# The first expert's rows by an indirect transfer, the last expert's sums and the end rearranged, tile sizes in steps of 64 bytes

**Profiler page.** One profiled execution on the slowest core, in us unless ns is written; L12 is line 12 of the kernel. 1 busy time (PEld: TensorE's weight loads), 2 busy tenths in 40 slices (PEclk: granted clock), 3 DMA queues, 4 the chain that ended last, 5 costly groups with the idle time before them and its releaser, 6 DMA issues.

```text
span 1412.7 us, 19574 instructions
## 1 busy us (share of the span) xinstructions
PE 1324.0 (94%) x6317; PEld 1037.9 (73%) x6317; DVE 1042.9 (74%) x1439; ACT 879.2 (62%) x1347; POOL 33.1 (2%) x53
## 2 busy tenths in 40 slices
PE   4999889999989998689999999999999999999994
PEld 1876667677768867568877787788788777877873
DVE  5644654444455456679899899888998998998896
ACT  2645543334335455457877777878778778778773
POOL 0000000000000000000000000000000000000000
PEclk9999989999998996779999999999999999999998
DMA  9966834867644560349999999999999999999960
GB/s 367 388 234 272 299 132 175 325 241 273 251 136 157 203 269 4 145 168 363 369 371 362 361 380 362 371 371 369 370 364 369 371 363 356 386 366 354 421 245 30
DMA packets 66003, 413.80 MB, mean 293 GB/s; under 512 B 6944, under 2 KB 13344, under 8 KB 18976
## 3 DMA queue, kind: packets, MB, share of 16 engines
q1 hardware_dynamic: 63520, 404.22, 74.9%
q0 software_dynamic: 2160, 7.87, 1.5%
q10 hardware_dynamic: 272, 1.05, 0.2%
HBM read 403.93 MB, written 9.18 MB: 292 GB/s over the span
## 4 chain that ended last, share of the span: by engine, by line
PE 83%; DVE 8%; issue 4%; ACT 2%; DMA 2%; SPq 0%; DVEq 0%; POOL 0%; POOLq 0%; ACTq 0%
PE bank L1450 24%; PE bank L1452 24%; PE bank L1451 24%; DVE w_lo L479 3%; PE bank L1468 2%; DMA raw<-in_w_static 2%; PE bank L1564 2%; PE bank L1698 2%; PE bank L1502 1%; PE bank L1593 1%; ACT w_hi L473 1%; PE bank L1577 1%; PE bank L1848 0%; PE bank L1494 0%; DVE act_f L1262 0%
## 5 line engine op out<-in xcount | busy, mean ns | idle before, releaser
L479 DVE TENSOR_TENSOR w_lo<-raw,w_hi 128x1024 fp32r<-128x1024 f32 (+2 forms) x662 | 764.7, 1206 | 140.3 <-ACT w_hi L473 140.0
L473 ACT ACTIVATE w_hi<-raw 128x1024 fp32r<-128x1024 f32 (+2 forms) x662 | 650.1, 1042 | 72.7 <-PE bank L1452 71.8
L1450 PE MATMUL bank<-w_hi,xg_hi 128*128 128x512 f32 x704 | 288.1, 409 | 4.1 <-DVE xg_lo L1366 4.1
L1452 PE MATMUL bank<-w_hi,xg_lo 128*128 128x512 f32 x704 | 279.6, 397 | 0.0
L1451 PE MATMUL bank<-w_lo,xg_hi 128*128 128x512 f32 x704 | 279.2, 397 | 0.0
L1450 PE MATMUL bank<-w_hi,TH 128*128 128x512 f32 (+2 forms) x400 | 158.2, 395 | 2.9 <-ACT TH L683 1.8
L1452 PEld LDWEIGHTS bank<-w_hi,xg_lo 128*128 128x128 f32 x704 | 132.9, 189 | 31.9
L1450 PEld LDWEIGHTS bank<-w_hi,xg_hi 128*128 128x128 f32 x704 | 133.0, 189 | 31.6 <-issue 4.2
L1451 PE MATMUL bank<-w_lo,TH 128*128 128x512 f32 (+2 forms) x400 | 154.7, 387 | 0.0
L1452 PE MATMUL bank<-w_hi,TL 128*128 128x512 f32 (+2 forms) x400 | 154.7, 387 | 0.0
L1451 PEld LDWEIGHTS bank<-w_lo,xg_hi 128*128 128x128 f32 x704 | 133.3, 189 | 27.6
(11 more groups left out here) (290 smaller groups left out, 1193.8 us busy)
## 6 DMA issues: line engine op xcount, KB each, us to landing
raw<-in_w_moe SPq DMA_DIRECT2D x264, 1024.0 KB, 4.9
raw<-in_w_static SPq DMA_DIRECT2D x103, 1024.0 KB, 6.2
raw<-in_w_static SPq DMA_DIRECT2D x8, 576.0 KB, 6.7
raw<-in_w_static SPq DMA_DIRECT2D x4, 768.0 KB, 15.6
y_scr<-consts SPq DMA_DIRECT2D x4, 512.0 KB, 9.2
results<-y_scr SPq DMA_DIRECT2D x4, 512.0 KB, 8.9
x<-in_x SPq DMA_DIRECT2D x1, 1024.0 KB, 7.8
gate_a<-in_b_ada SPq DMA_DIRECT2D x2, 512.0 KB, 8.9
```

Of the source, the lines that this page charges most:

```text
L473: nc.scalar.activation(w_hi[:, u.hi_slot, hs], raw[:, u.slot, cs], ACT.Copy).then_inc(hi_ready, 1)
L479: nc.vector.tensor_tensor(w_lo[:, u.slot, cs], raw[:, u.slot, cs], w_hi[:, u.hi_slot, hs].bitcast(F32), ALU.subtract).then_inc(lo_ready, 1)
L1450: nc.tensor.matmul(dst, hi, wh, start=first, stop=False)
L1452: return nc.tensor.matmul(dst, lo, wh, start=False, stop=last)
```

**Old kernel.**

- median of 3 runs: 1412.59 us (1412.36 to 1412.98)
- profiled execution, its own time: 1414.55 us
- its span in the profile: 1412.7 us
- TensorE / VectorE / ScalarE / GpSimd busy: 94% / 74% / 62% / 2%
- chain that ended last: TensorE 83%, VectorE 8%, issue 4%, ScalarE 2%, DMA 2%
- mean granted clock of TensorE: 0.96
- first expert matmul / last one begins: 614.01 / 1395.06 us
- last store to `out` issued: from 1407.65 us

**Computes.**

```python
def swiglu(h, w1, w3, w2):
    return (jax.nn.silu(h @ w1) * (h @ w3)) @ w2

def moe_ffn(h, w_router, w1, w3, w2):
    logits = (h @ w_router).astype(jnp.float32)
    top_v, top_i = lax.top_k(logits, TOP_K)
    top_w = jax.nn.softmax(top_v, axis=-1)
    gates = jnp.sum(jax.nn.one_hot(top_i, N_EXPERTS, dtype=jnp.float32) * top_w[..., None], axis=-2)
    y = jnp.zeros_like(h)
    for e in range(N_EXPERTS):
        y = y + gates[..., e:e + 1].astype(h.dtype) * swiglu(h, w1[e], w3[e], w2[e])
    return y

for l in range(DEPTH):
    ...
    x = x + (1.0 + gt_a) * token_mixer(h, positions, l, w_in[l], diff_lambda[l], diff_subln_g[l],
                                       rel_bias, mla_q_norm[l], w_uq[l], mla_kv_norm[l],
                                       w_ukv[l], w_o[l])
    h = rms_norm(x, g_ffn[l]) * (1.0 + sc_f) + sh_f
    y = swiglu(...) if l % 2 == 0 else moe_ffn(...)
    x = x + (1.0 + gt_f) * y
return rms_norm(x, g_final)
```

**Patch.**

- Tile sizes are rounded up to 64 bytes in place of 32, so every tile starts at a multiple of 64.
- The three-part rows and the 48 matmuls go. The index of each slot's row is made by two matmuls, copied to `row_of`, and GpSimd fetches the first pass's rows as it did the later ones; eight transposes turn them.
- In the last pass the four read-backs are issued at units 12 to 15 (12, 14, 16, 18 before). ScalarE weighs the second result of a token, VectorE does six operations of 1024 columns in blocks 4 to 9 (eight in blocks 6 to 9 before).
- At the end VectorE multiplies the last result by the gate ahead of the scatter, so one operation a quarter, not two, adds it to `x`. The last scaling and the store of the second 128 tokens are cut in two halves. A small GpSimd operation ahead of the last power goes.
- Ahead of layer 1's first norm and of layer 0's second one, the squares come before one split of a weight unit on ScalarE, and the remainder of that unit after the norm on VectorE.

```diff
-            return (n + 31) // 32 * 32
+            return (n + 63) // 64 * 64
...
-        xn_part = [sb(f"xn_part{i}", [P, TILES, D], BF16) for i in range(3)]
+        top[0] += 3 * size([P, D])
...
-                    if last and r in (12, 14, 16, 18):
+                    if last and r in (12, 13, 14, 15):
...
-                        a = (r - 12) // 2
+                        a = (TILES, 0, TILES + 1, 1)[r - 12]
...
-            for t in range(TILES):
-                sp.wait_ge(final_ready if t == 0 else out_act, 1)
-                sp.dma_start(out[0, t * P:(t + 1) * P, :], xn[:, t, :]).then_inc(stored, 16)
-            sp.wait_ge(stored, 16 * TILES)
+            for ready, n, t, cs in ((out_act, 1, 1, slice(0, NB)), (final_ready, 1, 0, slice(0, D)), (final_ready, 2, 1, slice(NB, D))):
+                sp.wait_ge(ready, n)
+                sp.dma_start(out[0, t * P:(t + 1) * P, cs], xn[:, t, cs]).then_inc(stored, 16)
+            sp.wait_ge(stored, 16 * 3)
...
+                    pool.wait_ge(xn_stored, 16)
+                    pool.wait_ge(index_ready, 1)
+                    nc.gpsimd.indirect_dma_start(rows[:], None, xn_scr, bass.IndirectOffsetOnAxis(ap=row_of[:], axis=0)).then_inc(rows_in, 16)
...
-                    pool.wait_ge(moe_in_x, 3)
-                    nc.gpsimd.tensor_tensor(ms[:, rms[("final", 1)], 4:6], neg_half[:, 0:2], neg_half[:, 0:2], ALU.mult)
...
-                    act_hi(act, split_unit(h0 + 2))
                     quarter_squares(("h", 1), [(FFN_ADDED - 3 + 2 * t + half, t, half) for t in range(TILES) for half in range(2)])
+                    act_hi(act, split_unit(h0 + 2))
...
-                for i in range(3 if l == 0 else 0):
+                for i in range(2 if l == 0 else 0):
                     act_hi(act, split_unit(H_WO[l] + 4 + i))
...
                 quarter_squares(("f", l), [(WO_ADDED[l][half] - 1 + t, t, half) for half in range(2) for t in range(TILES)])
+                if l == 0:
+                    act_hi(act, split_unit(H_WO[l] + 6))
...
-                    nc.scalar.activation(xn_part[0][:], xn[:], ACT.Copy).then_inc(xn_part_ready, 1)
...
-            act.wait_ge(xn_part_ready, 2)
-            nc.scalar.activation(xn_part[1][:], xn_rest[:], ACT.Copy).then_inc(xn_part_ready, 1)
...
+                    if last and j in (4, 5):
+                        t = j - 4
+                        act.wait_ge(results_in, 16 * (2 * t + 1))
+                        nc.scalar.activation(results[:, TILES + t, :], results[:, TILES + t, :], ACT.Copy, scale=top_w[:, t, 3:4]).then_inc(weighed, 1)
...
-            act.wait_ge(unit_done, Unit(ffn_index[("C", BLOCKS - 1)], n_last).done)
             for b in range(2):
-                nc.scalar.activation(y_hi[:, b * NB:(b + 1) * NB], bank[b], ACT.Copy).then_inc(y_hi_ready, 1)
+                act.wait_ge(y_gated, b + 1)
+                nc.scalar.activation(y_hi[:, b * NB:(b + 1) * NB], xg32[:, 4 * b:4 * b + 4, :].rearrange("p c s -> p (c s)"), ACT.Copy).then_inc(y_hi_ready, 1)
...
-            nc.scalar.activation(xn[:, 1, :], xn[:, 1, :], ACT.Copy, scale=rstd[:, rms[("final", 1)], 1:2]).then_inc(out_act, 1)
+            nc.scalar.activation(xn[:, 1, 0:NB], xn[:, 1, 0:NB], ACT.Copy, scale=rstd[:, rms[("final", 1)], 1:2]).then_inc(out_act, 1)
...
                 if l == 1:
                     late_mean("h", 1)
-                    dve_lo(dve, split_unit(h0 + 2))
...
                     late_norm("h", 1)
+                    dve_lo(dve, split_unit(h0 + 2))
...
                 late_mean("f", l)
-                if l == 0:
-                    dve_lo(dve, split_unit(H_WO[l] + 6))
...
                 late_norm("f", l)
+                if l == 0:
+                    dve_lo(dve, split_unit(H_WO[l] + 6))
...
-            dve.wait_ge(xn_part_ready, 1)
-            nc.vector.tensor_tensor(xn_rest[:], xn[:], xn_part[0][:], ALU.subtract).then_inc(xn_part_ready, 1)
...
-            dve.wait_ge(xn_part_ready, 3)
-            nc.vector.tensor_tensor(xn_part[2][:], xn_rest[:], xn_part[1][:], ALU.subtract).then_inc(xn_part_ready, 1)
...
+            nc.vector.tensor_copy(token_col[:, :, 0], col("token")).then_inc(token_cols, 1)
             build_slots(0)
-            nc.vector.tensor_copy(token_col[:, :, 0], col("token")).then_inc(token_cols, 1)
...
-            nc.vector.tensor_copy(row_of[:], col("token")[:, 0:1]).then_inc(index_ready, 1)
+            dve.wait_ge(indexed, 1)
+            nc.vector.tensor_copy(row_of[:], bank[7][:, SEQ + 4:SEQ + 5]).then_inc(index_ready, 1)
...
-            def take_results(a):
-
-                k, t = a // TILES, a % TILES
-                dve.wait_ge(results_in, 16 * (a + 1))
-                link(nc.vector.scalar_tensor_tensor(results[:, a, :], results[:, a, :], top_w[:, t, 2 + k:3 + k], gate_f[:], ALU.mult, ALU.mult))
-                mark(nc.vector.tensor_tensor(x[:, t, :], x[:, t, :], results[:, a, :], ALU.add))
+            def take_results(i):
+
+                t = i // 3
+                own = results[:, t, :]
+                if i % 3 == 0:
+                    dve.wait_ge(results_in, 16 * (2 * t + 2))
+                    dve.wait_ge(weighed, t + 1)
+                    mark(nc.vector.scalar_tensor_tensor(own, own, top_w[:, t, 2:3], results[:, TILES + t, :], ALU.mult, ALU.add))
+                elif i % 3 == 1:
+                    dve.wait_ge(dve_step, steps_done[0])
+                    mark(nc.vector.tensor_tensor(own, own, gate_f[:], ALU.mult))
+                else:
+                    dve.wait_ge(dve_step, steps_done[0])
+                    mark(nc.vector.tensor_tensor(x[:, t, :], x[:, t, :], own, ALU.add))
...
-                    if last and 6 <= j < 10:
-                        take_results(j - 6)
+                    if last and 4 <= j < 10:
+                        take_results(j - 4)
...
+            gated = [xg32[:, 4 * b:4 * b + 4, :].rearrange("p c s -> p (c s)") for b in range(2)]
+            dve.wait_ge(unit_done, Unit(ffn_index[("C", BLOCKS - 1)], n_last).done)
+            for b in range(2):
+                nc.vector.tensor_tensor(gated[b], bank[b], gate_f[:, b * NB:(b + 1) * NB], ALU.mult).then_inc(y_gated, 1)
...
-                nc.vector.tensor_tensor(y_lo[:, cs], bank[b], y_hi[:, cs].bitcast(F32), ALU.subtract).then_inc(y_lo_ready, 1)
+                nc.vector.tensor_tensor(y_lo[:, cs], gated[b], y_hi[:, cs].bitcast(F32), ALU.subtract).then_inc(y_lo_ready, 1)
...
+            for i in range(4):
+                t, cs = i // 2, slice((i % 2) * NB, (i % 2 + 1) * NB)
+                dve.wait_ge(scattered, i + 1)
+                nc.vector.scalar_tensor_tensor(x[:, t, cs], bank[5 + i % 3], gate_t[:, t, bass.ds(n_pass, 1)], x[:, t, cs],
+                                               ALU.mult, ALU.add).then_inc(moe_in_x, 1)
...
+            nc.vector.tensor_tensor(xn[:, 1, 0:NB], x[:, 1, 0:NB], gate_a[:, 0:NB], ALU.mult).then_inc(g_scaled, 1)
             late_mean("final", 1)
-            nc.vector.tensor_tensor(xn[:, 1, :], x[:, 1, :], gate_a[:], ALU.mult).then_inc(g_scaled, 1)
...
+            nc.vector.scalar_tensor_tensor(xn[:, 1, NB:], x[:, 1, NB:], rstd[:, r, 1:2], gate_a[:, NB:], ALU.mult, ALU.mult).then_inc(final_ready, 1)
...
-                        for n, (t, part) in enumerate((t, part) for t in range(TILES) for part in xn_part):
-                            ins = nc.tensor.matmul(dst, part[:, t, c * P:(c + 1) * P], slot_of[:, t, :], start=(n == 0), stop=(n == 5))
+            def index_rows():
+
+                for t in range(TILES):
+                    ins = nc.tensor.matmul(bank[7][:, SEQ + 4:SEQ + 5], slot_of[:, t, :], token_col[:, t, 0:1], start=(t == 0), stop=(t == TILES - 1))
+                ins.then_inc(indexed, 1)
+
+            def turn_rows():
+
+                for b in range(2):
+                    for c in range(4):
+                        ins = nc.tensor.transpose(bank[5 + b][:, c * P:(c + 1) * P], rows[:, (4 * b + c) * P:(4 * b + c + 1) * P], ident)
+                    ins.then_inc(gathered, 1)
...
-            gather(0)
+            pe.wait_ge(token_cols, 1)
+            pe.wait_ge(slots_built, 1)
+            index_rows()
+            pe.wait_ge(rows_in, 16)
+            turn_rows()
```

More of the change, by code:

```diff
@@ L280, in build @@
         logits = at_offset("logits", [P, SEQ], F32, top[0] - size([P, KC, SLOTS]))
-        xn_rest = at_offset("xn_rest", [P, TILES, D], F32, top[0])
         xg_hi = sb("xg_hi", [P, KC, SLOTS], F32R)
@@ L365, in build @@
         bias_out, bias_in, lam_loaded = sem("bias_out"), sem("bias_in"), sem("lam_loaded")
-        router_split, xn_part_ready, routed, chosen, top_exp, placed_ps = (sem(n) for n in ("router_split", "xn_part_ready", "routed", "chosen", "top_exp", "placed_ps"))
+        router_split, routed, chosen, top_exp, placed_ps = (sem(n) for n in ("router_split", "routed", "chosen", "top_exp", "placed_ps"))
```

(39 more changed lines are left out.)

**After the run.** New time over old: 0.984, so faster.

| | before | after |
|---|---|---|
| median, us (4 runs each) | 1412.47 (1408.18 to 1412.98) | 1388.63 (1386.45 to 1391.14) |
| ratio of the medians, 95% interval | | 0.984 (0.9815 to 0.9864) |
| profiled execution, us | 1414.55 | 1386.45 |
| its span, us | 1412.7 | 1384.6 |
| first expert matmul, us from the start | 614.01 | 606.69 |

The account below looks back on a forecast made before the run. TensorE was taken to set the pace (83% of the chain of waits). Router +0.5, last expert -3.5, end -1.7 and two norms -2.6 summed to -7.3 us, 1405.3 us; predicted 1405.5 us, 8 in 10 between 1401 and 1410.

Parts of the forecast that it names:

- I expect nothing of the 64-byte starts: All tiles, sizes rounded to 64 bytes: claimed to bring no change in time, no term in the sum.
- the terms of the sum: Whole kernel: router +0.5, last expert -3.5, end -1.7, two norms -2.6, together -7.3 us.
- only chains between its stretches and its stalls can move the time: TensorE, whole kernel: at 83% of the chain of waits it sets the pace; its own work was given no gain.
- Last expert: Four blocks there: one VectorE operation of about 1.25 us replaces two, nearly ending TensorE's 1.05 us waits; -3.5 us.
- End: After the last expert: gate ahead of scatter costs 0.7 us, four operations replace eight, last addition near 1401.6; -1.7 us.
- Two norms: A 2.0 us split of ScalarE leaves the way from last addition to mean; about -1.3 us each, -2.6 us.
- Router: Before the first expert matmul: routing starts about 3 us earlier, a longer index, fetch and transpose chain offsets it; +0.5 us.

**Why the prediction missed, and the cause.**

**The cause.** The prediction gave -7.3 us and the kernel became 23.8 us faster. The step that failed was the one sentence "I expect nothing of the 64-byte starts": this term, put at nothing without a reason, measured about 12 us. Rounding tile sizes to 64 instead of 32 bytes moved the experts' stationary tiles (xg_hi, xg_lo, expert_aT) from 160 to 64 modulo 256, while the moving weight tiles stayed at 128. The time between two of their matmuls fell from 0.2331 to 0.2292 us, and a pass from 96.85 to 95.4 us. Up to the last 40 us of the experts that is 10.9 us; the dense layer's matmuls gained 1.2 us in the same way. Together they are about half of the gain. Rounding alone, in the kernel before, took it from 1414.0 to 1398.5 us (0.9902, 0.988 to 0.9924) with passes of 95.4 us. The changed kernel with the old rounding took 1398.4 us with passes of 96.9 us. What counts is the distance between the two operands' starts, not a multiple of 64: with all tiles at multiples of 64 but stationary tiles 128 bytes from the moving ones the kernel took 1396.7 us and a pass 96.6, and with all of them at 192, so 0 bytes apart, 1385.2 us and 94.8.

**The rest was priced too low as well.** The changed kernel with the old rounding was 15.6 us below the kernel before, where the terms of the sum came to 7.3. Its profiled span is 14.0 us shorter than that of the kernel before. Of these, 11.9 lie where the edits are: 5.2 in the last expert, 3.6 at the end, 2.3 in the first of the two norms, 0.8 in the router. Another 1.5 are a stretch at 1.2 GHz near 412 us that only the trace of before has; the last 0.6 were not traced to an edit.

**What in the profile could have told it.** Matmuls of one shape and type ran at two speeds in the kernel before, at the same granted clock (1.00). The attention's, six apart in the timeline of before:

```profile
237.40 0.39 PE L1450 MATMUL bank<-w_hi,TH 128*128 128x512 f32 x1
...
238.76 0.39 PE L1450 MATMUL bank<-w_hi,TH 128*128 128x512 f32 x1
```

take 1.36 us, the experts' 1.40. The duration column (0.39 and 0.40) hides it, since the matmuls overlap; the distances of the starts show it. With 3,168 expert matmuls (704 x 3 + 352 x 3) the difference, 0.006 us each, makes an estimated 19 us that the slower matmuls cost. The prediction held TensorE's own time for fixed ("only chains between its stretches and its stalls can move the time"), although TensorE was 83% of the chain of waits.

**Last expert: -3.5 forecast, -5.0 measured.** The forecast was that one VectorE operation in a block, in place of two, lets TensorE wait less for its operand. The mechanism was right: one operation of 1.24 us is done before TensorE needs the result. Four waits of TensorE for expert_aT there, 3.6 us together, are gone, and with them a slower first matmul behind each wait (the second one starts 0.33 us later, not 0.23). The shorter matmuls have no part in it: with the old rounding this stretch gained 5.2 us.

**End: -1.7 forecast, -3.5 measured.** The forecast was that the gate ahead of the scatter saves four operations, and that what follows gains and loses about as much. From the last expert matmul's end: the last addition comes 1.97 us sooner (8.05 to 6.08 us), as forecast (1.9). From there to the end of GpSimd's power takes 1.04 us less (2.80 to 1.76), which was not foreseen. The second VectorE operation behind the norm costs 0.68, and the smaller last store saves 1.18 (5.08 to 3.90 us from the last operation to the end). So behind the addition 1.5 us more were saved than lost, where the forecast had a small loss. The power is the instructive one. Timeline of before:

```profile
1404.50 1.22 DVE L1439 TENSOR_TENSOR xn<-x,gate_a 128x1024 f32<-128x1024 f32 x1
1404.66 1.65 POOL L613 TENSOR_TENSOR rstd<-ms,neg_half 128x2 f32<-128x2 f32 x1 [1.09 <-DVE ms L1024]
```

GpSimd's power took 1.65 us while VectorE multiplied two operands. In the kernel after that multiplication, now a half of 0.69 us, ends before the power starts, and the power takes 0.73. The Trainium skill says, on the page "SBUF — State Buffer" in the section "Who interferes with whom", that a VectorE instruction with two inputs in SBUF contends with a GpSimd instruction that reads SBUF. The trace agrees where VectorE's operation came first. Three of the four powers of this line in the kernel before started 0.16 us behind such an operation and ended 0.55 to 0.59 us after that operation's end; they took 1.65, 1.61 and 1.14 us. The fourth, ahead of the router, took 0.70 us: there the operation of VectorE with two inputs, of 0.23 us, started behind the power. In the kernel after all four took 0.69 to 0.73 us.

**Two norms: -2.6 forecast, -1.1 measured.** The forecast was that a split of ScalarE leaves the way from the last addition to the mean in both norms. It did so in one of them only; there the mean comes 0.85 us sooner after the last addition. The power beside it went from 1.61 to 0.70 us, since VectorE no longer splits weights at that moment; later steps give 0.67 us back. In the other norm the way from the last addition to the next step of ScalarE is 3.57 us in both kernels: the power's 0.44 us vanish behind TensorE's transposes. So in these two traces the term was more than double what came of it. In the changed kernel with the old rounding the way in the first norm took 2.6 us, not 4.9 as before and 3.8 after: there TensorE's twelve transposes ran at the full clock (1.5 us, against 2.8 in the trace of after).

**Router: +0.5 forecast, -0.4 measured.** The forecast was that the routing starts about 3 us earlier and that the indices, the fetch and the transposes eat it up. From the norm's power to the first expert matmul 31.48 us became 31.04. The slots stand 3.2 us earlier, the fetch lands 4.4 us after its issue (5.9 had been taken, the median of the later fetches), and TensorE idles 5.54 us. That the new chain eats what the shorter routing gives was right.

**What is not the change's.** Of the 28.1 us between the two profiled spans, some 5.8 us are stretches at 1.2 GHz that the trace of before has and the trace of after has not: 3.1 us ahead of 93 us, 1.5 near 412 us and 1.2 of the 1.4 behind the first expert matmul. The first is in the trace of the changed kernel with the old rounding too (6.8 us at 1.2 GHz from 34.4 us, 3.4 from 78.8), and there the low clock also lasts 5.8 us behind the first expert matmul, as before. In the second, the matmuls of the kernel before go from 0.23 to 0.43 us apart without any wait of their own:

```profile
411.22 0.39 PE L1450 MATMUL bank<-w_hi,dense_aT 128*128 128x512 f32 x1
...
411.70 0.63 PE L1452 MATMUL bank<-w_hi,dense_aT 128*128 128x512 f32 x1
412.13 0.63 PE L1450 MATMUL bank<-w_hi,dense_aT 128*128 128x512 f32 x1
...
415.10 0.40 PE L1451 MATMUL bank<-w_lo,dense_aT 128*128 128x512 f32 x1
```

TensorE had idled 1.47 us ahead of 410.42 us; in the trace of after it idled 1.47 us at the same place and the clock stayed high. The medians lie 23.8 us apart, 4.3 less than the two spans; stretches of this size fit the difference. The shares of the single edits other than the tile starts are read from traces; no run did one of them alone.

**What stays open.** Why the distance matters inside the chip. Whether part of the clock's difference comes of the change: the mean granted clock was 0.960 to 0.962 in 18 of 21 executions of the kernel before and 0.968 in three, 0.964 to 0.971 in four of the kernel after, and 0.967 to 0.969 in four of the kernel before with the rounding alone. The moving tiles were never moved alone, and distances other than 0, 32, 64, 128, 192 and 224 were not tried. With all tiles at 192 a pass of 94.5 us had been worked out and 94.8 was measured: the first matmuls behind each group of transposes stay at 0.230 to 0.236 us before they settle at 0.227.

**What to carry to other kernels.**

When TensorE bounds a stretch, compare the distance between matmul starts for the same shape, type and clock across different operands before you call its time fixed; 0.004 us a matmul was the largest part of this gain. For matmuls like these, lay stationary and moving tiles out at the same start modulo 256, and treat any edit that shifts addresses as an edit of the matmul time. Do not let a short GpSimd step on a critical path start just behind a long VectorE operation with two inputs in SBUF.

**What the runs showed of the hardware that was not expected.**

Full-clock matmuls of 128x512 in fp32r, each with its own weight load, start 0.227 to 0.228 us apart when the stationary tile starts 0 bytes (modulo 256) from the moving one, 0.229 at 192, 0.2325 at 128 (0.2322 to 0.2328), 0.233 at 32 and 224 and 0.2334 at 64. For back-to-back matmuls of 512 columns at the full clock the Trainium skill gives 215.7 ns start to start (page "TensorE: Matmul & The Clock Gate", section "Wait — 56ns, not 53.3ns?"). No stretch read here comes down to it: 227 ns is the least mean that these fp32r matmuls show.

The same stationary start was slow or fast by where the other operand lay: 192 gave 0.2333 to 0.2334 us beside moving tiles at 128 and 0.227 to 0.228 beside moving tiles at 192. The page "SBUF — State Buffer" of the Trainium skill, section "Who interferes with whom", lists two independent read ports for TensorE, one for the moving operand and one for weight loads. From independent ports alone no effect of the distance would be expected; the measured 3% (0.227 to 0.2334 us) differ, and they decide here.
